# MLP hidden activations produced transposed (weight block stationary, 256 tokens moving) in a two-block transformer kernel

## The diff under test

In steps 2 to 8 of each MLP the operands of the up projection change places: a block of 128 weight columns is stationary and all 256 tokens move, so that the result arrives transposed. A step has 96 matmuls of 256 columns in four sweeps over K, one for each weight block, instead of 48 of 512 columns. Results alternate between banks 6, 7 and banks 4, 5. Relu and square are as before; the high part of `hT` is now copied from `hb` in SBUF once the down projection before has finished with `hT`, and the low part is the difference of both. The transposes of these steps are gone. The last step has its own buffer `hT_last`. TensorE now waits for `hT` of the first step before the second up projection. ScalarE squares before it waits for the next up panel, and VectorE makes the low parts of both panels before the low part of the hidden block.

```diff
--- before.py
+++ after.py
@@ -334,8 +334,8 @@
         HI_AT = HEADS * S_COLS
         ring_lo = sb("ring_lo", [P, 2, PANEL], F32R)
         xT = sb("xT", [P, KT, SEQ], F32R)
-        hT = sb("hT", [P, 2, 4, SEQ], F32R)
-        sb("between", [P, TILES * PCOLS - 2 * 4 * SEQ + HI_AT])
+        hT, hT_last = (sb(name, [P, 2, 4, SEQ], F32R) for name in ("hT", "hT_last"))
+        sb("between", [P, TILES * PCOLS - 2 * 2 * 4 * SEQ + HI_AT])
         ring_hi = sb("ring_hi", [P, 2, PANEL], F32R)
         xT_lo = sb("xT_lo", [P, KT, SEQ], F32R)
         ps = ctx.enter_context(nc.psum_tensor("ps", [P, 8, NC], F32))
@@ -781,9 +781,24 @@
                             last.then_inc(up_done, 1)
                     last.then_inc(panel_used, 1)
 
-                def turn_hidden(j):
-
-                    pe.wait_ge(hid_ready, j + (base + 1))
+                def up_turned(rel, u, i=0):
+
+                    parts = [ring_hi[:, (first + rel) % 2, :], ring_lo[:, (first + rel) % 2, :]]
+                    for m in range(4):
+                        to = ps[:, (6, 4)[u] + m // 2, m % 2 * SEQ:(m % 2 + 1) * SEQ]
+                        for k in range(KT):
+                            if m == 0 and k % (KT // CHUNKS) == 0:
+                                split_step(rel, i, k * CHUNKS // KT)
+                            at = k * NC + m * P
+                            last = three(to, [a[:, at:at + P] for a in parts], [a[:, k, :] for a in (xT, xT_lo)],
+                                         k == 0, k == KT - 1)
+                        if m == 1:
+                            last.then_inc(up_done, 1)
+                    last.then_inc(panel_used, 1)
+
+                def turn_hidden():
+
+                    pe.wait_ge(hid_ready, layer + 1)
                     for k in range(4):
                         for t in range(TILES):
                             at = (k % 2) * SEQ + t * P
@@ -791,7 +806,7 @@
                     last.then_inc(hidt_done, 1)
 
                 def down(j, rel, i=0, start=False, stop=False):
-                    slot = (first + rel) % 2
+                    slot, hidden = (first + rel) % 2, hT_last if stop else hT
                     parts = ring_hi[:, slot, :], ring_lo[:, slot, :]
                     pe.wait_ge(hidt_ready, j + (base + 1))
 
@@ -799,7 +814,7 @@
                         for n in range(2):
                             at = k * D + n * NC
                             last = three(ps[:, 2 * t + n, :],
-                                         [hT[:, a, k, t * P:(t + 1) * P] for a in range(2)],
+                                         [hidden[:, a, k, t * P:(t + 1) * P] for a in range(2)],
                                          [a[:, at:at + NC] for a in parts], start and k == 0, stop and k == 3)
                         return last
 
@@ -819,14 +834,14 @@
                     last.then_inc(panel_used, 1)
 
                 up(0, between=between)
-                turn_hidden(0)
-                up(1)
+                turn_hidden()
+                pe.wait_ge(hidt_ready, base + 1)
+                up_turned(1, 0)
                 down(0, 2, start=True)
-                with pe.Fori(1, MLP_CH - 1) as j:
-                    turn_hidden(j)
-                    up(1, j)
-                    down(j, 2, j)
-                turn_hidden(MLP_CH - 1)
+                with pe.Fori(0, (MLP_CH - 2) // 2) as i:
+                    for u in range(2):
+                        up_turned(2 * u + 3, 1 - u, i * 2)
+                        down(i * 2 + (u + 1), 2 * u + 4, i * 2)
                 down(MLP_CH - 1, 2 * MLP_CH - 1, stop=True)
                 pe.drain().then_inc(panel_used, 1)
 
@@ -1256,23 +1271,36 @@
                     act.drain()
                     f(hb, hb, ACT.Square).then_inc(hid_ready, 1)
 
-                def evict_hidden(j):
-                    act.wait_ge(hidt_done, j + (base + 1))
-                    copy(hT[:, 0], ps[:, 6:8, :].rearrange("p a (b c) -> p (a b) c", b=2))\
-                        .then_inc(hidt_hi, 1)
+                def step(i, u, hidden):
+
+                    rel = i * 4 + (2 * u + 1)
+                    act.wait_ge(hidt_ready, i * 2 + (base + u + 1))
+                    for m in range(2):
+                        if m == 0:
+                            act.wait_ge(up_done, i * 2 + (base + u + 2))
+                        else:
+                            act.wait_ge(panel_used, rel + (first + 1))
+                        f(hb[:, m, :], ps[:, (6, 4)[u] + m, :], ACT.Relu)
+                        if m == 0:
+                            upper(first, 2 * u + 2, i * 4)
+                    act.drain()
+                    f(hb, hb, ACT.Square)
+                    upper(first, 2 * u + 3, i * 4)
+                    act.drain()
+                    if hidden is hT:
+                        act.wait_ge(panel_used, rel + (first + 2))
+                    copy(hidden[:, 0], over(hb, [[SEQ, 4], [1, SEQ]])).then_inc(hidt_hi, 1)
 
                 relu(0, 0, 0)
                 upper(first, 1)
                 relu(1, 0, 0)
                 square()
-                with act.Fori(0, MLP_CH - 1) as j:
-                    evict_hidden(j)
-                    relu(0, j + 1, j * 2 + 1)
-                    upper(first, 2, j * 2)
-                    relu(1, j + 1, j * 2 + 1)
-                    square()
-                    upper(first, 3, j * 2)
-                evict_hidden(MLP_CH - 1)
+                act.wait_ge(hidt_done, layer + 1)
+                copy(hT[:, 0], ps[:, 6:8, :].rearrange("p a (b c) -> p (a b) c", b=2)).then_inc(hidt_hi, 1)
+                with act.Fori(0, (MLP_CH - 2) // 2) as i:
+                    for u in range(2):
+                        step(i, u, hT)
+                step((MLP_CH - 2) // 2, 0, hT_last)
 
             def expert_gates(tick):
 
@@ -1637,17 +1665,20 @@
             def mlp(layer):
                 base, name = MLP_CH * layer, f"mlp{layer}"
 
-                def lower_hidden(j):
+                def lower_hidden(j, src, hidden=hT):
                     dve.wait_ge(hidt_hi, j + (base + 1))
-                    v.tensor_tensor(hT[:, 1], ps[:, 6:8, :].rearrange("p a (b c) -> p (a b) c", b=2),
-                                    hT[:, 0].bitcast(F32), ALU.subtract).then_inc(hidt_ready, 1)
+                    v.tensor_tensor(hidden[:, 1], over(src, [[SEQ, 4], [1, SEQ]]),
+                                    hidden[:, 0].bitcast(F32), ALU.subtract).then_inc(hidt_ready, 1)
 
                 lower(name, 1)
-                with dve.Fori(0, MLP_CH - 1) as j:
-                    lower_hidden(j)
+                lower_hidden(0, ps[:, 6:8, :])
+                with dve.Fori(0, MLP_CH - 2) as j:
                     lower(name, 2, j * 2)
                     lower(name, 3, j * 2)
-                lower_hidden(MLP_CH - 1)
+                    lower_hidden(j + 1, hb)
+                lower(name, 2 * MLP_CH - 2)
+                lower(name, 2 * MLP_CH - 1)
+                lower_hidden(MLP_CH - 1, hb, hT_last)
 
             def dense(name, done):
                 lower(name, 1)
```

## The computation

```python
D_MODEL, SEQ, DEPTH = 1024, 256, 2
D_FF = 4 * D_MODEL

def squared_relu_mlp(x, w_up, w_down):
    return jnp.square(jax.nn.relu(x @ w_up)) @ w_down

for layer in range(DEPTH):
    ...                                   # attention, then layer norm
    h = layer_norm(DEEPNORM_ALPHA * h + squared_relu_mlp(h, w_up[layer], w_down[layer]), ...)
```

## Baseline

| | us |
|---|---|
| time, median of 3 executions | 2594.8 (2583.61 to 2595.01) |
| profiled execution, its own time | 2580.89 |
| its span in the profile | 2578.8 |
| TensorE matmuls busy | 2174.9 (84% of the span) |
| TensorE weight loads busy | 1267.5 (49%) |
| VectorE busy | 1408.5 (55%) |
| ScalarE busy | 877.5 (34%) |
| 8 x 16 transposes of the hidden blocks (L790), busy | 16.7 |
| first MLP, about | 210 to 395 |
| second MLP, about | 590 to 770 |

### One profiled run, no edit

How to read it: one execution, slowest core, us unless ns; L and a number is a source line. 1 busy time by engine, 2 the same in 40 slices (tenths; PEclk the granted TensorE clock), 3 DMA queues, 4 the chain that set the end, 5 groups by cost and what they waited for, 6 DMA issues and landing times.

```text
span 2578.8 us, 24047 instructions
## 1 busy us (share of the span) xinstructions
PE 2174.9 (84%) x7298; PEld 1267.5 (49%) x7298; DVE 1408.5 (55%) x2912; ACT 877.5 (34%) x2119; POOL 1148.3 (45%) x1075
## 2 busy tenths in 40 slices
PE   5879998889989986798888988788899897667776
PEld 4656886668867743354333444343445343223332
DVE  2365445364447438864584753495645475654443
ACT  2344453444424423363222242232234232122121
POOL 0100000000000017767667757677666767677675
PEclk8999999999999889899998999898999999878888
DMA  8504544224443449989999999999999999989997
GB/s 231 192 17 163 188 174 160 114 82 179 179 171 139 172 159 411 327 321 376 415 411 377 411 412 367 391 413 382 376 415 354 402 404 364 338 315 383 363 372 285
DMA packets 165575, 754.64 MB, mean 293 GB/s; under 512 B 18320, under 2 KB 18464, under 8 KB 152544
## 3 DMA queue, kind: packets, MB, share of 16 engines
q0 software_dynamic: 149168, 544.02, 55.8%
q1 hardware_dynamic: 13952, 197.14, 19.7%
q10 hardware_dynamic: 2352, 12.24, 1.2%
HBM read 749.13 MB, written 4.19 MB: 292 GB/s over the span
## 4 chain that ended last, share of the span: by engine, by line
PE 42%; POOL 13%; DVE 12%; DMA 10%; issue 9%; another core or an unknown queue 4%; ACT 2%; DVEq 1%; ACTq 0%; POOLq 0%; SPq 0%
POOL Z L2151 13%; PE ps L854 12%; DMA Z<-v,experts 8%; PE ps L641 6%; PE ps L642 6%; PE ps L643 6%; PE ps L874 5%; DVE Z L1785 4%; DMA Z<-u,experts 1%; DMA ring<-panels 1%; PE ps L994 1%; PE ps L929 1%; PE ps L920 1%; DVE ring_lo L1634 1%
## 5 line engine op out<-in xcount | busy, mean ns | idle before, releaser
L854 PE MATMUL ps<-Z 128*128 128x512 f32 x2048 | 1015.2, 652 | 253.7 <-DMA Z<-v,experts 173.7
L854 PEld LDWEIGHTS ps<-Z 128*128 128x128 f32 x2048 | 417.4, 209 | 813.9 <-issue 563.1
L1785 DVE CUSTOM_DVE_ANT_0 Z<-Z,xn 128x1024 f32<-128x1024 f32 x512 | 608.7, 1224 | 292.3 <-DMA Z<-u,experts 212.0
L2151 POOL DMA_INDIRECT Z<-u,experts x512 | 564.4, 1102 | 361.9 <-issue 156.9
L2151 POOL DMA_INDIRECT Z<-v,experts x512 | 559.8, 1093 | 229.0 <-issue 143.4
L1634 DVE TENSOR_TENSOR ring_lo<-ring,ring_hi 128x1024 fp32r<-128x1024 f32 x212 | 246.0, 1220 | 272.2 <-ACT ring_hi L1158 272.2
L641 PE MATMUL ps<-ring_hi,xT_lo 128*128 128x512 f32 x592 | 237.3, 401 | 32.0 <-DVE xT_lo L1682 18.0
L1158 ACT CAST ring_hi<-ring 128x1024 fp32r<-128x1024 f32 x212 | 206.9, 1050 | 127.0 <-DMA ring<-panels 117.3
L874 PE MATMUL ps<-ring,o 128*128 128x512 f32 x560 | 246.0, 593 | 0.7 <-ACT o L1301 0.7
L642 PE MATMUL ps<-ring_lo,xT 128*128 128x512 f32 x592 | 232.2, 392 | 0.0
L643 PE MATMUL ps<-ring_hi,xT 128*128 128x512 f32 x592 | 232.1, 392 | 0.0
(11 more groups left out here) (261 smaller groups left out, 2035.5 us busy)
## 6 DMA issues: line engine op xcount, KB each, us to landing
ring<-panels SPq DMA_DIRECT2D x93, 2048.0 KB
Z<-u,experts POOLq DMA_INDIRECT x512
Z<-v,experts POOLq DMA_INDIRECT x512
gain<-gains ACTq DMA_DIRECT2D x4, 1024.0 KB, 7.6
pj<-keys ACTq DMA_DIRECT2D x4, 1024.0 KB
bias_lines<-xn POOLq DMA_DIRECT2D x1, 3072.0 KB, 38.6
gain<-gains ACTq DMA_DIRECT2D x5, 512.0 KB, 6.1
Z<-bias_lines POOLq DMA_DIRECT2D x1, 2048.0 KB, 9.6
```

Source lines behind the costliest of these rows:

```text
L854: last = mm(ps[:, c, :], diag[s], vrow[s][:, c * NC:(c + 1) * NC], start=slot == 0, stop=slot == SLOTS - 1)
L1785: v.tensor_tensor_reduce(out=urow[s], in0=urow[s], in1=xn[:, t, :], scale=1.0, scalar=0.0, op0=ALU.mult, op1=ALU.add, accum_out=hdot[:, t, ...
L2151: g.indirect_dma_start(out=rows[s], out_offset=None, in_=tables[layer], in_offset=bass.IndirectOffsetOnAxis(ap=experts[:, t, slot:slot + 1 ...
```

## Timing with the edit

The kernel now needs 0.96% more time.

The changed kernel takes 2612.34 us (median of 16 executions, 2598.03 to 2635.13) against 2586.67 us for the kernel before on the same chip (2573.38 to 2605.81). The ratio is 1.0096, with an interval of 1.0068 to 1.0124: slower by about 1%. The profiled execution has a span of 2607.7 us.

The account below looks back on a forecast made before the run. The prediction took TensorE as the bound in the two MLPs. Its terms, -11 us transposes, +10 us shorter matmuls, +4 us new waiting, summed to +3 us: 2597 us against 2594.8 us before, range 2583 to 2622 us.

Parts of the forecast that it names:

- within 0.5%: Whole kernel: time within 0.5% of the 2594.8 us before, chance 0.55; faster by more 0.15, slower by more 0.30.
- weight loads that no longer hide: MLP up projections: 0.03 us more for each of 1,344 matmuls, 40 us, 2635 us; slower by over 0.5%: 0.30.
- transposes of 14 steps gone: TensorE, seven steps in each MLP: the removed transposes save 14 x 0.8 = 11 us.
- 96 matmuls of 256 columns for 48 of 512, without waits: Each changed up projection: 0.121 us per matmul with its load hidden, 11.6 us against 10.9 us; 14 add 10 us.
- first sweep waits for the low parts, 12 steps: First weight block's sweep over K, 2.9 us, against VectorE's 4.63 us: 0.4 us waiting per step, +4 us.
- wait ahead of the second up projection: Each MLP: a new wait of nearly 2.55 us until banks 6 and 7 are emptied, cancelling a wait removed.
- wait ahead of the last down projection: Each MLP: the wait of 2.55 us goes; with the new wait for banks 6 and 7, zero in sum.
- VectorE's head start: Up panel's four low parts: begun at 269.38 us, needed from about 271.4 us, in the profile before the change.

## Review

### Why the prediction missed the size, and where it was right

**The outcome and its main cause.** The changed kernel is about 1% slower (ratio 1.0096, 1.0068 to 1.0124), +23.9 us in the two MLPs by the profiles. The forecast was 2 to 3 us slower, with "within 0.5%" as the likeliest case. The range held the time, but only by its width: the sum was some 21 us short, and the one way to slower that the forecast named, weight loads that no longer hide, isn't what happened. The cause is not the shorter matmuls but three waits of TensorE, made by the order in which the new code asks for things, and the half clock (1.2 instead of 2.4 GHz) behind two of them. The largest is the first sweep over K of each transposed up projection, which waits for VectorE's low parts: +13.2 us. Taking all three away (two weight blocks side by side in each sweep, free banks for the first transposed projection, the copy into `hT_last` ahead of the cast of the last panel), with every transposed up projection kept, brought the MLPs from 360.8 us to 326.7 us, below the 337.0 us of before, and the kernel to 0.9961 (0.9932 to 0.999) of the time before.

The sum for both MLPs, by starts in the profiles (the row on the last down projection by TensorE's idle time):

| | forecast, us | measured, us |
|---|---|---|
| transposes of 14 steps gone | -11 | -(14 x 0.79) = -11.1 |
| 96 matmuls of 256 columns for 48 of 512, without waits | +10 | 14 x (11.52 - 10.99) = +7.4 |
| first sweep waits for the low parts, 12 steps | +4 | +13.2 |
| wait ahead of the second up projection | +5 | 2 x 2.61 = +5.2 |
| wait ahead of the last down projection | -5 | (3.95 + 4.27) - (2.55 + 2.69) = +3.0 |
| half clock behind the wait at the start | 0 | (13.04 + 13.87) - 2 x 11.52 = +3.9 |
| rest (half clock at the end, +1.1; two late panels, +1.0) | 0 | +2.3 |

**Right: the matmul streams.** The forecast was a pitch (distance from start to start) of 0.121 us for 256 columns, from 0.227 us for 512, and that the weight load just hides under it. The trace has 72 matmuls in 8.63 us, 0.120 us each. An up projection without waits costs 0.53 us more than before, where the forecast had 0.7 us. A load alone costs 0.11 us, read before the change from a matmul of 0.50 us behind a wait, where others last 0.39 us; after the change, likewise, the first matmul behind a wait lasts 0.39 instead of 0.28 us. The Trainium skill, "TensorE: Matmul & The Clock Gate", section "LDWEIGHTS (loading the stationary operand)", puts the load at the number of columns divided by 1.2 ns, an estimate of 107 ns for 128 columns; the 0.11 us agree. The trace's own record of a load is longer, 0.19 us, but the loads start 0.12 us apart and overlap, as the matmuls do. The rival "the loads no longer hide, +40 us" was wrong: the same matmuls in another order run without a gap.

**Mis-sized: the sweep that starves.** The mechanism was forecast, that a sweep over K with one weight block eats a chunk (6 matmuls) in 0.72 us while VectorE makes one every 1.16 us. Its size was put at 0.4 us per step and is 1.1 us (12.62 us mean for the projection less 11.52 us, 12 times). That the last chunk alone sets the size was right: in each of the 12 steps the sweep of 24 matmuls lasts 5.50 us less VectorE's head start over it, for instance 5.50 - (276.63 - 275.03) = 3.90 us, and the gaps ahead of the second and third chunk add nothing of their own. What failed is the head start, taken from the kernel before as 2.0 us: it is 1.28 to 1.85 us, 1.52 us in the mean, and this makes 0.5 us. From the end of an up projection to ScalarE's cast of the next up panel it now takes 8.40 us in the mean, against 7.74 us before; why the panels come later is not shown. The other 0.15 us or so are the step from VectorE to TensorE (0.05 us) and the next weight load, which nothing covers after a wait (0.11 us). The chain of waits now runs through the panel's transfer (7.87 us in one step), its cast, the low parts and TensorE. With two weight blocks side by side (12 matmuls, 1.44 us, for each chunk) the MLPs lost 13.1 us and the projections fell to 11.51 us.

**Wrong: the wait ahead of the last down projection.** The forecast had this wait of 2.55 us gone in each MLP, and set it off against the new wait at the start. `hT_last` is a buffer of its own and was free, but the instruction that fills it stood behind another wait: ScalarE first waited for the last down panel and cast it (square done at 385.90 us, panel at 392.07 us, copy at 396.04 us), and VectorE had the same order. So the wait grew from 2.55 to 3.95 us in the first MLP and from 2.69 to 4.27 us in the second. Putting the copy ahead of the cast took 13.8 us out of the two MLPs: 8.5 us of waits, 4.3 us of half clock behind them, and 1.0 us that the edit doesn't explain. This is the step that a reader of the diff could have caught: a second buffer takes away one wait, and the engine's own queue keeps the next.

**Right in kind, not made good: the wait at the start.** It was forecast (the first transposed up projection writes banks 6 and 7, which have to be read first) at nearly the size that came, 2.6 us in each MLP, but it was set off against a wait that didn't go. Writing banks 4 and 5, which were free, removed it with no other change.

**Left out: the clock.** After the 2.36 us wait at the start the granted clock was 0.50 (1.2 of 2.4 GHz) between 229 and 232 us, and 13 matmuls were 0.213 us apart; after 3.95 us, matmuls of 512 columns ran 0.43 us apart. The section "Part 1: The HAM clock gate" of the same page of the Trainium skill says that the gate takes two levels, half and full; the trace shows these two. With the wait at the start removed the clock was 1.00 from 228 to 240 us, the matmuls at half clock (13 in one MLP, 22 in the other) were gone, and the two MLPs took 8.5 us less, of which 5.2 us is the wait itself. So a wait of 2 to 4 us cost up to about twice its length here. It didn't always: the 2.55 us wait of the kernel before in its first MLP was followed by matmuls 0.23 us apart, the 2.69 us wait in its second by 13 of them 0.43 us apart.

### What to carry to other kernels

When an operand swap halves what one chunk of data feeds, compare the rate of the first sweep with that of the engine that prepares the chunks, chunk by chunk, and let more output blocks share each chunk if it is the faster one. A buffer added to let work start early did nothing here until the instruction that fills it stood ahead of the waits of its own engine; follow that queue line by line. Take the head start of the preparing engine with a margin: it was 0.5 us shorter after the change than before it. Price a wait of TensorE at its length and, as a possibility, at some matmuls at half clock behind it.

### What the runs showed of the hardware

Matmuls of the type fp32r with 256 moving columns and a fresh 128x128 weight block each ran 0.120 us apart, against 0.227 us with 512 columns: the same product costs 11.52 us with 96 of them and 10.99 us with 48, only 5% more, although the weight load of 0.11 us hides with 0.01 us to spare. The half clock came after idle time and not with the density of loads: the same stream had a clock of 0.50 behind a wait of 2.36 us and 1.00 without the wait. How long the half clock lasts varied: behind the same wait of 2.36 us it was 13 matmuls in the first MLP and 22 in the second.
